# A new order of work around a hybrid layer's openings and ends, with eight weight pieces in flight late

## The diff under test

SLOTS goes from seven to nine. The late ring has eight raw and low parts, the slots 4, 7, 5 and 8 first, and the high parts of all late pieces lie in a ring of four (HI_SLOT); ScalarE's cast of a late piece waits until the piece four before it is used. In the opening, the first weights' transfer is issued ahead of the second token tile's, pick and b_shift signal another semaphore (norms_in), the bias row's product goes behind the weight rows' products, the weight cast and its low part go ahead of the token tile's, and kv_half is split into quarters. In attention's first part the four ag pieces are projected earlier and turned queries come before turned keys; the second keys' turn goes behind the first scores. In its last stage one side piece goes ahead of the last softmax's turn. Late, some casts are reordered, and z's first turn and the order of wout's products are changed. The diff, cut to its core:

```diff
--- before.py
+++ after.py
-SLOTS = 7
+
+SLOTS = 9
+LATE_FROM = {4: 4, 7: 4, 5: 8, 8: 8}
...
-        if n == N_WV or n == N_WV + 2:
-            ring.insert(0, 4 if n == N_WV else 5)
+        if n == N_WV:
...
+HI_SLOT = [SLOT[n] if n < N_WV else SLOT[N_WV - 4 + (n - N_WV) % 4] for n in range(NS)]
+PREV_HI = [n - 4 if n >= N_WV else None for n in range(NS)]
...
+        def w_high(n):
+            return w[HI_SLOT[n]][0][:]
+
         def w_cols(n, part, k, width=W, at=0):
             a = k * width + at
-            return w[SLOT[n]][part][:, a:a + W]
+            return (w_high(n) if part == 0 else w[SLOT[n]][1])[:, a:a + W]
...
-                eng.wait_ge(ag_out, e + 1)
+                eng.wait_ge(ag_out, 2 - e)
...
-                if SLOT[n] in (4, 5) and PREV[n] is None:
-                    sp.wait_ge(op_unit, T + 4 * (SLOT[n] - 3))
+                if SLOT[n] in LATE_FROM and PREV[n] is None:
...
             load_ada(2)
+            load_w(N_KV)
             load_x(1)
-            load_w(N_KV)
             load_ada(3)
...
+                if PREV_HI[n] is not None:
+                    wait_used(act, PREV_HI[n])
+                act.copy(w_high(n), w_raw(n)).then_inc(w_hi, 1)
 
...
-            act.dma_start(pick[:], pick_in).then_inc(brow_in, 16)
...
-            act.dma_start(b_shift[0:2, :], b_ada[0, 0:D].partition_broadcast(2)).then_inc(nw_in, 16)
-            act.wait_ge(vec_in_s, 16)
+            act.dma_start(b_shift[0:2, :], b_ada[0, 0:D].partition_broadcast(2)).then_inc(norms_in, 16)
+            act.wait_ge(first_in, 48)
             act.activation(vec_cols[:], vec_cols[:], ACT.Silu).then_inc(vec_ready, 1)
             act.wait_ge(zeroed, 4)
-            for dst, src in ((rope_own[:], rope_in[0]),
+            for dst, src in ((pick[:], pick_in), (rope_own[:], rope_in[0]),
                              (qk_norm[:, 0, :], q_norm_w[0].partition_broadcast(P)),
                              (qk_norm[:, 1, :], k_norm_w[0].partition_broadcast(P))):
                 act.dma_start(dst, src).then_inc(norms_in, 16)
             act.wait_ge(vec_ready, 1)
             act.copy(c_wide[:, :, 0:2], vec_cols[:].rearrange("p (v k) -> p k v", k=KT)).then_inc(c_wide_done, 1)
 
...
+            for half in range(2):
+                hi_kvw(N_KV, half)
             for i in range(2):
                 high_x(i, 0)
-                hi_kvw(N_KV, i)
             squares(1)
             act.wait_ge(slot_lg, 1)
             mask_heads(mask_of(0), 0, lambda h: log_gamma[:, 0, h:h + 1], None)
             mask_heads(mask_b[:, 0, :], 1, lambda h: log_gamma[:, 1, h:h + 1], None)
-            mask_ctx(0)
             for i in range(2):
                 high_x(i, 1)
             for half in range(2):
                 hi_kvw(N_KV + 1, half)
+            mask_ctx(0)
 
...
+                    hi_w(N_AG)
+                elif o == 9:
+                    hi_w(N_AG + 1)
                     scale_p(3)
-                elif o == 9:
-                    hi_w(N_AG)
                     scale_p(4)
                 elif o == 10:
-                    hi_w(N_AG + 1)
+                    hi_w(N_AG + 2)
                     scale_p(5)
...
-            high_k(0)
+            hi_w(N_AG + 3)
             act.wait_ge(q_turned, 1)
             act.copy(flat(aqT[0][:]), span(0, 2)).then_inc(q_hi, 1)
-            hi_w(N_AG + 2)
-            hi_w(N_AG + 3)
-            high_k(1)
-            act.copy(v_hi[:], v_raw[:]).then_inc(v_hi_done, 1)
-
-            def gate_ag(ch):
-                wait_used(act, N_AG + 2 * ch + 1)
-                act.activation(ag[:, ch * W:(ch + 1) * W], ps[:, 6 + ch, :], ACT.Silu).then_inc(ag_out, 1)
-
-            gate_ag(0)
+            high_k(0)
             act.wait_ge(p_summed, 1)
             act.copy(sum_bc[:], ps[:, 2, :]).then_inc(sum_out, 1)
             hi_w(N_GATED)
+
+            def gate_ag(ch):
+                wait_used(act, N_AG + 2 * ch + 1)
+                act.activation(ag[:, ch * W:(ch + 1) * W], ps[:, 7 - ch, :], ACT.Silu).then_inc(ag_out, 1)
+
+            gate_ag(0)
+            hi_w(N_GATED + 1)
             gate_ag(1)
-            hi_w(N_GATED + 1)
+            high_k(1)
+            act.copy(v_hi[:], v_raw[:]).then_inc(v_hi_done, 1)
...
             squares_y(2)
             high_late(9)
+            root_y(2)
             high_y(1)
             high_late(10, 11)
             squares_y(3)
+            high_late(12)
+            root_y(3)
             high_y(2)
-            high_late(12, 13)
+            high_late(13, 14)
             high_y(3)
-            high_late(14, 15, 16, 17)
+            high_late(15, 16)
 
             def high_z(ch):
                 act.wait_ge(z_turned, ch + 1)
                 act.copy(flat(zT[0][:, 4 * ch:4 * ch + 4, :]), ps[:, ch, :]).then_inc(zT_hi, 1)
 
+            high_late(17)
             high_z(0)
             high_late(18)
             high_z(1)
@@ -1187,7 +1212,7 @@
...
-                    dve.wait_ge(nw_in, 80)
+                    dve.wait_ge(nw_in, 64)
+                elif m == 2:
+                    dve.wait_ge(norms_in, 80)
...
             ada_sum(0)
+            lo_kvw(N_KV, 0)
+            ada_col(0)
+            raw_x(0, 0)
+            lo_kvw(N_KV, 1)
+            low_x(0, 0)
+            raw_x(1, 0)
+            low_x(1, 0)
             mask_logs()
-            ada_col(0)
-            for i in range(2):
-                raw_x(i, 0)
-            for i in range(2):
-                low_x(i, 0)
-                lo_kvw(N_KV, i)
...
+            lo_w(N_AG + 1)
             masked(8)
-            lo_w(N_AG + 1)
             masked(9)
+            lo_w(N_AG + 2)
+            lo_w(N_AG + 3)
 
             def low_k(g):
                 dve.wait_ge(kT_hi, g + 1)
                 dve.tensor_tensor(kT[1][:, g, :], span(3, 3, KEYS), kT[0][:, g, :].bitcast(F32), ALU.subtract).then_inc(kT_lo, 1)
 
-            low_k(0)
             dve.wait_ge(q_hi, 1)
             dve.tensor_tensor(flat(aqT[1][:]), span(0, 2), flat(aqT[0][:]).bitcast(F32), ALU.subtract).then_inc(q_lo, 1)
-            lo_w(N_AG + 2)
-            lo_w(N_AG + 3)
-            low_k(1)
+            low_k(0)
             lo_w(N_GATED)
-            lo_w(N_GATED + 1)
 
             def maxima(u):
                 dve.wait_ge(s_done, u + 1)
@@ -1516,6 +1542,9 @@
...
                 maxima(u)
+                if u == 0:
+                    lo_w(N_GATED + 1)
+                    low_k(1)
                 if u % 2:
                     lo_w(N_GATED + GATED_AT[u - 1][-1] + AHEAD)
...
                     pe.wait_ge(zeroed, 3)
-                    pe.wait_ge(brow_in, 32)
                     pe.wait_ge(c_wide_done, 1)
                 if m >= 2:
                     pe.wait_ge(cols_out, m - 1)
-                if n >= 2:
-                    pe.matmul(ps[0:COLS, bank, :], inj[:], b_scale[:, (n - 2) * W:(n - 1) * W], start=True, stop=False)
                 for k in range(KT):
                     if k % 4 == 0:
                         pe.wait_ge(ada_in[2 * n + k // 4], 16)
                     g = k % 4
                     ins = pe.matmul(ps[COLS * g:COLS * (g + 1), bank, :], c_wide[:, k, :], ada_block(n)[:, k, :],
-                                    start=k < 4 and (g > 0 or n < 2), stop=k >= 4)
+                                    start=k < 4, stop=k >= 4 and (g > 0 or n < 2))
+                if n >= 2:
+                    pe.wait_ge(brow_in, 16)
+                    ins = pe.matmul(ps[0:COLS, bank, :], inj[:], b_scale[:, (n - 2) * W:(n - 1) * W], start=False, stop=True)
                 ins.then_inc(ada_used, 1)
 
...
+            def kv_quarter(i, half, q):
+                if q == 0:
+                    pe.wait_ge(h_lo, no_of(i, half))
+                if i == 0:
+                    pe.wait_ge(kvw_lo, 2 * half + q + 1)
+                kv(i, range(4 * half + 2 * q, 4 * half + 2 * q + 2), half == 0 and q == 0, half == 1 and q == 1)
+
             def kv_half(i, half):
-                pe.wait_ge(h_lo, no_of(i, half))
                 for q in range(2):
-                    if i == 0:
-                        pe.wait_ge(kvw_lo, 2 * half + q + 1)
-                    kv(i, range(4 * half + 2 * q, 4 * half + 2 * q + 2), half == 0 and q == 0, half == 1 and q == 1)
+                    kv_quarter(i, half, q)
 
             turn_x(0)
             ada_rows(0)
@@ -1766,8 +1801,9 @@
             turn_x(1)
             kv_half(0, 0)
             ada_rows(1)
+            kv_quarter(1, 0, 0)
             ada_cols(1)
-            kv_half(1, 0)
+            kv_quarter(1, 0, 1)
             turn_x(2)
             kv_half(0, 1)
...
+            pe.wait_ge(p_done, UNIT_OF[6])
+            project(N_AG, 7, own)
+            project(N_AG + 1, 7, own)
+            turn_queries()
             turn_keys(0)
-            turn_queries()
-            pe.wait_ge(p_done, T)
-            project(N_AG, 6, own)
-            project(N_AG + 1, 6, own)
-            turn_keys(1)
-            project(N_AG + 2, 7, own)
```

(106 more changed lines are left out.)

## The program it belongs to

```python
hx = rms_norm(x, norm_w) * (1 + scale) + shift      # scale, shift, gate = silu(c) @ w_ada + b_ada
ret_k, ret_v, att_k, att_v, ret_q, ret_g, att_q, att_g, mg_ret, mg_att = split_cols(hx @ w_in)
y_ret = (retention_forward(...) + retention_backward(...)) normed per head, * silu(ret_g)
y_att = softmax(q k^T / sqrt(128)) v * silu(att_g)   # 8 query heads, 2 key heads, 1,280 keys, rotary
y = sigmoid(mg_ret) * (y_ret @ w_o_ret) + sigmoid(mg_att) * (y_att @ w_o_att)
out = x + gate * (y @ w_out)
```

## Baseline

| what | value |
|---|---|
| time, median of 3 runs | 491.53 us (487.62 to 515.8) |
| the profiled execution's own time | 487.05 us |
| its span, slowest core | 485.2 us |
| cores 0 to 3: median span, mean granted clock | 483.4 us, 0.926 |
| cores 4 to 7: median span, mean granted clock | 466.5 us, 0.989 |
| TensorE busy, slowest core | 444.2 us (92%) |
| VectorE, ScalarE, GpSimd busy | 295.9, 282.6, 162.0 us |
| TensorE in the chain that ended last | 79% |
| TensorE busy from 0 to 48 us, slowest core | 26.38 us (1.97 + 5.45 + 8.76 + 10.20) |
| DMA from 24 to 36 us, slowest core | 312 GB/s, a share of 0.90 |

### One profiled run, no edit

How to read it: one execution, slowest core, us unless ns; L and a number is a source line. 1 busy time by engine, 2 the same in 40 slices (tenths; PEclk the granted TensorE clock), 3 DMA queues, 4 the chain that set the end, 5 groups by cost and what they waited for, 6 DMA issues and landing times.

```text
span 485.2 us, 5325 instructions; the slowest of 8 cores (463.2 to 485.2 us)
## 1 busy us (share of the span) xinstructions
PE 444.2 (92%) x2070; PEld 358.2 (74%) x2070; DVE 295.9 (61%) x299; ACT 282.6 (58%) x391; POOL 162.0 (33%) x109
## 2 busy tenths in 40 slices
PE   1478999999999999989799995999999999999896
PEld 1056777788789888868589864887888888888675
DVE  0056546698953796597574444485816352978685
ACT  3075995757754744617899466594444442776550
POOL 2000003163882485241347103383753950000000
PEclk9999999999999999999899998788888888888779
DMA  7988376076883116316565556733445537899921
GB/s 217 336 309 286 101 206 181 1 224 216 238 233 109 49 51 205 92 43 188 159 238 197 181 209 222 213 130 131 153 154 208 163 146 259 259 319 342 336 89 43
DMA packets 18191, 90.21 MB, mean 186 GB/s; under 512 B 2411, under 2 KB 3947, under 8 KB 9206
## 3 DMA queue, kind: packets, MB, share of 16 engines
q1 hardware_dynamic: 16992, 89.08, 56.7%
q10 hardware_dynamic: 1174, 0.79, 0.7%
HBM read 87.24 MB, written 2.62 MB: 185 GB/s over the span
## 4 chain that ended last, share of the span: by engine, by line
PE 79%; DVE 8%; DMA 5%; ACT 4%; issue 2%; ACTq 1%; POOL 0%; DVEq 0%; POOLq 0%
PE ps L1672 58%; PE ps L2007 13%; PE ps L1684 5%; DMA b_shift<-b_ada_dram 4%; DVE w_lo L1190 2%; DMA w_raw<-stream_dram 2%; ACT w_hi L754 2%; PE ps L1726 1%; DVE own_raw L1256 1%; DVE xs L1258 1%; DVE w_lo L1196 0%; DVE p_raw L1383 0%; ACT sums L842 0%; PE ps L1950 0%; PE ps L1944 0%
## 5 line engine op out<-in xcount | busy, mean ns | idle before, releaser
L1190 DVE TENSOR_TENSOR w_lo<-w_raw,w_hi 128x2048 fp32r<-128x2048 f32 x43 | 102.8, 2414 | 15.4 <-ACT w_hi L754 15.3
L754 ACT CAST w_hi<-w_raw 128x2048 fp32r<-128x2048 f32 x56 | 105.8, 1908 | 4.6 <-DMA w_raw<-stream_dram 4.6
L663 POOL TENSOR_TENSOR w_lo<-w_raw,w_hi 128x2048 fp32r<-128x2048 f32 x13 | 63.1, 4854 | 134.9 <-ACT w_hi L754 134.9
L1672 PE MATMUL ps<-w_hi,own_hi 128*128 128x512 f32 x120 | 50.4, 420 | 3.7 <-DVE w_lo L1190 2.5
L1672 PE MATMUL ps<-w_lo,own_hi 128*128 128x512 f32 x120 | 48.9, 407 | 0.0
L1672 PE MATMUL ps<-w_hi,own_lo 128*128 128x512 f32 x120 | 48.8, 407 | 0.0
L739 POOL TENSOR_TENSOR hn_lo<-hn_raw,hn_hi 128x512 fp32r<-128x512 f32 x20 | 31.5, 1597 | 33.4 <-ACT hn_hi L1114 33.4
L1672 PE MATMUL ps<-w_hi,hx_hi 128*128 128x512 f32 x80 | 33.3, 417 | 3.6 <-DVE w_lo L1196 3.6
L2007 PE MATMUL ps<-p_hi,hn_hi 128*128 128x512 f32 x80 | 35.1, 439 | 0.0
L2007 PE MATMUL ps<-p_hi,hn_lo 128*128 128x512 f32 x80 | 34.6, 433 | 0.0
L2007 PE MATMUL ps<-p_lo,hn_hi 128*128 128x512 f32 x80 | 34.6, 433 | 0.0
(11 more groups left out here) (254 smaller groups left out, 1020.0 us busy)
## 6 DMA issues: line engine op xcount, KB each, us to landing
w_raw<-stream_dram SPq DMA_DIRECT2D x62, 1024.0 KB, 6.6
ada<-ada_dram SPq DMA_DIRECT2D x8, 1024.0 KB, 13.4
xh<-tokens_dram SPq DMA_DIRECT2D x10, 512.0 KB, 6.9
hn_raw<-tokens_dram SPq DMA_DIRECT2D x16, 256.0 KB, 2.9
c_rows<-xh SPq DMA_DIRECT2D x2, 512.0 KB, 4.7
cT_rows<-xh SPq DMA_DIRECT2D x2, 512.0 KB, 4.1
xs<-cT_rows SPq DMA_DIRECT2D x2, 512.0 KB, 5.3
hn_raw<-c_rows SPq DMA_DIRECT2D x4, 256.0 KB, 5.4
```

Of the source, the lines that this page charges most:

```text
L663: pool.tensor_tensor(w[SLOT[n]][1][:], w_raw(n), w[SLOT[n]][0][:].bitcast(F32), ALU.subtract).then_inc(w_lo_pool, 1)
L754: act.copy(w[SLOT[n]][0][:], w_raw(n)).then_inc(w_hi, 1)
L1190: dve.tensor_tensor(w[SLOT[n]][1][:], w_raw(n), w[SLOT[n]][0][:].bitcast(F32), ALU.subtract).then_inc(w_lo_dve, 1)
L1672: ins = pe.matmul(out, stat[a], mov[b], start=start and k == 0 and i == 0, stop=stop and k == len(terms) - 1 and i == 2)
```

## Timing with the edit

The edit saved 6.2% of the run time.

The changed kernel takes 458.39 us (median of 6 runs, 458.17 to 459.35) beside 487.05 us for the kernel before (median of 6, 484.76 to 515.8): a ratio of 0.9378, with a 95% interval of 0.9319 to 0.9436, so 28.7 us off.

A forecast was written before the change was run, and what follows sets the result against it. TensorE was taken to bound the kernel, busy for 444.2 of 485.2 us on the slowest core. Closing its holes was to bring 5 + 2 + 4 + 2 = 13 us off 491.5, so 478 us, range 464 to 490.

The forecast's parts named there:

- The opening: Before and around the first adaLN product: 5 of 11.1 us of TensorE's holes (7.5 and 3.6 us) close, as transfers are dense.
- Attention's first part: TensorE's waits of 2.0 us for p_raw and 2.5 us for a late low part; gate pieces start earlier: 2 us.
- its last stage: Attention's last stage: TensorE stands 4.5 us for the turned softmax; a side piece of 12 matmuls goes ahead: 4 us.
- The end: Kernel's end: z's first turn slips between two halves (0.8 us and the merge before it), last weights come earlier: 2 us.
- The sum of 13 us for the waits: Whole kernel: 5 + 2 + 4 + 2 = 13 us off 491.5 us.
- The new wait of ScalarE's cast of a late piece until the piece four before it is used: Late pieces: costs little, as three casts can still run ahead of TensorE; no size given.
- The base and the clock: Whole kernel: 13 us off 491.5 us; mean granted clock 0.926 on die 0, 0.989 on die 1.
- a denser TensorE may be granted less: TensorE's granted clock: a denser TensorE may get less, which could take some gain back; no size given.
- The strongest way to the other side: Transfers hold the opening, the clock falls earlier, casts open new waits; only attention's last hole closes: 491 us.

## Review

### Why the prediction was wrong

The larger part of the 28.7 us is the clock of TensorE, and the waits that the prediction counted are the smaller part. In the profile of the kernel before, cores 4 to 7 kept their clock, and the change takes 12.1 us from their median span (466.5 to 454.4 us); cores 0 to 3 were 16.9 us longer (483.4 us), and in the changed kernel they are not. What made them longer is a stretch of about 160 us in which TensorE was granted 0.81 of its clock. It began 6 to 9 us after TensorE had started again behind a wait of 3.5 to 4.5 us, ahead of attention's last softmax turn (up to 298 to 302 us). Such a stretch cost a core 17.6 us, as the cores with it and without it in one execution show (medians of 474.8 and 457.2 us).

The changed kernel has no such wait. With nothing but 12 matmuls put back behind the last softmax's turn, so that the wait is there again (4.7 us), it took 477.5 us in place of 457.7 us on one chip, in six of six executions against none of eight. With the same 12 matmuls moved ahead in the kernel before, and nothing else, it took 487.4 us beside 490.8 us: in seven of eight executions cores lost their clock, and in the one that was traced the stretch began at about 224 us, 9 us after an earlier wait of 2.0 us. With attention's part of the change alone, which closes both waits, it took 465.8 us beside 490.8 us.

Point by point:

- **The opening, forecast at 5 us.** Right in its mechanism, a little over-sized. TensorE's busy time up to 96 us went from 75.8 to 80.2 us (core 5 of the two profiles), so 4.4 us were gained there; with the opening's part of the change alone, the cores that kept their clock (a mean of 0.97 or more) were 3.2 us shorter (medians of 465.3 and 468.5 us). The transfers held it as forecast: the wait of 7.5 us for the table pick became 3.5 us for the adaLN weights. The prediction named b_shift but counted no wait of TensorE for it; that wait, for the sums, went from 3.2 to 0.9 us. Alone, with attention's waits open, this part did nothing for the time (492.6 beside 492.4 us), as the slowest core is then one with a stretch at 0.81.
- **Attention's first part at 2 us and its last stage at 4 us.** Near. With attention's part alone, the cores that kept their clock had a median of 461.7 us against 469.0 us, 7.3 us; with the 12 matmuls' move alone 464.9 us, 4.1 us, so 3.2 us are left for the first part. On a chip where every core kept its clock the move gave 3.8 us on the median of the cores and only 2.1 us on the slowest one (470.5 beside 472.6 us).
- **The end, forecast at 2 us.** By what is left near 3.5 us: the whole change brought the cores that kept their clock 14.0 us (468.5 to 454.5 us), less 3.2 and 7.3. The end was not measured by itself, so this is not shown. The sum of 13 us for the waits stands beside these 14.0 us, or the 12.1 us of the two profiles.
- **The new wait of ScalarE's cast of a late piece until the piece four before it is used, said to cost little.** Right: TensorE has no wait of over 1.1 us for a late low part.
- **The base and the clock: the step that failed.** The prediction took its 13 us off the slowest core's 491.5 us and let the clock stand, or fall further since "a denser TensorE may be granted less". The sign was wrong: the denser kernel was granted more, a mean of 0.985 or more on every core in 14 of 14 executions, where the kernel before had 0.926 on cores 0 to 3. The term that the sum held at nothing was worth 16.9 us. The two medians that the prediction named, 0.926 and 0.989, went with that difference in span, and the step that asks what begins or ends it was left out. The windows behind the wait of 4.5 us, the very wait whose end was forecast, showed the fall to 0.81. The median of 491.5 us over three runs was also 4.5 us above the 487.05 us that the kernel before took beside the changed one, as its times spread from 485 to 516 us.
- **The strongest way to the other side, 491 us** (the opening held by its transfers, an earlier fall of the clock, new waits of the casts). None of it came in the changed kernel: the opening was 3.2 to 4.4 us shorter, no core lost its clock, and the casts opened no wait of over 1.1 us.

The page TensorE: Matmul & The Clock Gate of the Trainium skill, under "Seeing it yourself", tells of a peak-current limit that takes a whole die to 13/16 of the clock once three of its cores run dense matmuls, and keeps it there while the load lasts. The level agrees with the traces (0.81). Three things differ here, and the measurement decides: the changed kernel, with TensorE busy for 93% of the span, ran on all eight cores in 14 executions with every mean at 0.985 or more; the low stretch ended by itself after some 160 us while TensorE stayed busy; and it came on pairs of cores. By that page's rule the changed kernel would have had the low clock too.

Four things stay open. A wait is not enough for the fall: in the profile of the kernel before all eight cores had the waits of 2.0 and 3.5 to 4.5 us, and a third of 2.5 us up to 237 us, and only four cores fell, once each; on one chip the kernel before kept its clock in seven of seven executions, while in the 28 others it took 484.8 us or more. Nor are attention's waits the only thing behind it: with attention's part alone one execution took 513.4 us with four cores at means of 0.811 to 0.847, and by an estimate a fall in attention that lasted to the end would leave 0.89, so that one began earlier. The kernel before had such times too (3 of 28 executions at 515 us and more); the changed kernel had none in 14, which is too few to say that it can't. The earlier wait was never closed by itself, so that it sets off the fall is read from the place of the fall alone. And what in the hardware ties a short wait, or the dense work behind it, to the fall isn't shown; the runs changed the order of work only, and neither the data nor the number of cores.

### What to carry to other kernels

When the cores of one execution differ in span, look at the granted clock in windows before working out what a change is worth: find where it first leaves 1.00 and what TensorE did some microseconds before. A wait of 2 to 5 us on TensorE between two dense stretches can be worth several times its length (here a wait of 4.7 us cost some 2 us by itself and 17.6 us by the clock), and independent matmuls moved into it closed it. Close all such waits: with the late one alone closed seven of eight executions lost their clock after the earlier one, and with the late one alone left open six of six did on one chip, though only one of five on another. Judge a part of the change with the others in place, and compare cores that kept their clock with each other.

### What the runs showed of the hardware that was not expected

- The stretch at 0.81 has a length of its own: about 304 to 466 us in one kernel, about 223 to 384 us in two others, about 309 to 471 us on core 3 of the kernel before. It began 6 to 11 us after TensorE had started again behind a wait, it doesn't end at the next wait, and it doesn't need the clock to have been at half.
- It takes pairs of cores. In all executions whose cores are on record, cores 0 and 1, 2 and 3, 4 and 5, 6 and 7 lost or kept their clock together: 477.2 and 473.6 us at 0.934 and 0.937 for cores 0 and 1, with the other six at 0.987 or more; in another execution cores 6 and 7 had 514.1 and 516.5 us at 0.82 while cores 4 and 5 had 492.2 and 493.2 us at 0.89 and 0.88.
- A core can be low for longer than one stretch. One stretch left means near 0.93; cores at 0.82, in executions of 513 us and more, were by an estimate at 0.81 for some nine tenths of the time ((1 - 0.82) / 0.19). No trace shows whether that is one stretch or several in a row.
- The same kernel can hold or lose its clock by the chip: with the 12 matmuls put back, one of five executions lost it on one chip and six of six on another.
